# Stick-breaking attention two heads a step, the output projection by contraction tiles, and late buffers moved by 128 bytes

**Trace summary.** How to read it: one execution, slowest core, us unless ns; L and a number is a source line. 1 busy time by engine, 2 the same in 40 slices (tenths; PEclk the granted TensorE clock), 3 DMA queues, 4 the chain that set the end, 5 groups by cost and what they waited for, 6 DMA issues and landing times.

```text
span 1430.2 us, 22336 instructions
## 1 busy us (share of the span) xinstructions
PE 1388.9 (97%) x8333; PEld 1171.9 (82%) x8333; DVE 1074.6 (75%) x1233; ACT 858.5 (60%) x993; POOL 90.0 (6%) x126
## 2 busy tenths in 40 slices
PE   7999999999999999999999999999999999999995
PEld 7887788899997987878888888888888888888884
DVE  4477766755556642598888888898888888888987
ACT  4654444344443446367777777767777777767772
POOL 1353021000000003000000000000000000000000
PEclk9999999999999999999999999999999999999998
DMA  9530015776543510779899999999999999999991
GB/s 307 158 119 30 2 56 159 223 223 182 177 147 104 177 60 2 236 249 365 285 366 366 311 366 364 313 367 336 338 368 308 366 366 310 366 366 312 366 359 61
DMA packets 293712, 355.20 MB, mean 248 GB/s; under 512 B 7116, under 2 KB 266250, under 8 KB 293642
## 3 DMA queue, kind: packets, MB, share of 16 engines
q1 hardware_dynamic: 293642, 354.25, 74.2%
HBM read 353.17 MB, written 1.05 MB: 248 GB/s over the span
## 4 chain that ended last, share of the span: by engine, by line
PE 55%; DVE 1%; issue 0%; ACT 0%; DVEq 0%
PE bank L750 54%; PE bank L1407 1%; DVE bn L2242 0%; DVE x_tok L2260 0%; DVE x_tok L2494 0%; DVE x_tok L2265 0%; PE bank L1365 0%; DVE out_lo L2417 0%; ACT out_hi L1838 0%; DVE exp_ht_lo L1924 0%; DVE exp_h L2451 0%; ACT exp_ht_hi L1462 0%; DVE mean_var L2249 0%; DVE variance_eps L2251 0%; DVEq L2486 0%
## 5 line engine op out<-in xcount | busy, mean ns | idle before, releaser
L2347 DVE TENSOR_TENSOR exp_w_lo<-raw,exp_w_hi 128x2048 fp32r<-128x2048 f32 x264 | 599.8, 2290 | 72.7 <-ACT exp_w_hi L1462 70.7
L1462 ACT ACTIVATE exp_w_hi<-raw 128x2048 fp32r<-128x2048 f32 x264 | 498.8, 1911 | 19.1 <-PE bank L750 19.1
L750 PE MATMUL bank<-exp_w_hi,gathered_hi 128*128 128x512 f32 x704 | 285.6, 406 | 0.0
L750 PE MATMUL bank<-exp_w_lo,gathered_hi 128*128 128x512 f32 x704 | 277.5, 394 | 0.0
L750 PE MATMUL bank<-exp_w_hi,gathered_lo 128*128 128x512 f32 x704 | 277.4, 394 | 0.0
L1919 DVE TENSOR_TENSOR w_lo<-raw,w_hi 128x1024 fp32r<-128x1024 f32 x132 | 157.5, 1228 | 53.7 <-ACT w_hi L1462 53.2
L750 PEld LDWEIGHTS bank<-exp_w_hi,gathered_lo 128*128 128x128 f32 x704 | 132.5, 188 | 31.4
L750 PEld LDWEIGHTS bank<-exp_w_lo,gathered_hi 128*128 128x128 f32 x704 | 133.1, 189 | 27.0
L750 PEld LDWEIGHTS bank<-exp_w_hi,gathered_hi 128*128 128x128 f32 x704 | 132.5, 188 | 27.0
L750 PE MATMUL bank<-w_hi,operand_hi 128*128 128x256 f32 x528 | 149.2, 283 | 3.0 <-DVE x_tok L2235 1.6
L1462 ACT ACTIVATE w_hi<-raw 128x1024 fp32r<-128x1024 f32 x132 | 133.4, 1054 | 25.0 <-PE bank L750 20.1
(11 more groups left out here) (344 smaller groups left out, 1948.0 us busy)
## 6 DMA issues: line engine op xcount, KB each, us to landing
raw<-in_exp_gate_up SPq DMA_DIRECT2D x176, 1024.0 KB, 9.5
raw<-in_exp_down SPq DMA_DIRECT2D x88, 1024.0 KB, 11.5
raw<-in_ffn_gate_up SPq DMA_DIRECT2D x44, 512.0 KB, 5.2
raw<-in_a_w_in_first SPq DMA_DIRECT2D x11, 1024.0 KB, 5.4
raw<-in_ffn_down SPq DMA_DIRECT2D x22, 512.0 KB, 6.3
raw<-in_w_o SPq DMA_DIRECT2D x8, 1024.0 KB, 5.1
raw<-in_w_kv_shared SPq DMA_DIRECT2D x6, 1024.0 KB, 5.0
raw<-in_mem_kv SPq DMA_DIRECT2D x4, 1024.0 KB, 10.0
```

What stands on the lines that cost most here:

```text
L750: return nc.tensor.matmul(out, lhsT, rhs, start=start, stop=stop, skip_group_check=True)
L1462: return nc.scalar.activation(out, in_, ACT.Copy)
L2347: v.tensor_tensor(MWL[:, RING_AT[r], :], RAW[:, at:at + MPIECE], MWH[:, RING_AT[r], :].bitcast(F32), ALU.subtract).then_inc(lo_done, 1)
```

**Old kernel.**

| what | value |
|---|---|
| median of 3 runs | 1435.83 us (1432.74 to 1436.83) |
| the profiled execution, its own time | 1431.96 us |
| its span in the profile | 1430.2 us |
| TensorE busy (matmuls) | 1388.9 us, 97% |
| VectorE busy | 1074.6 us, 75% |
| ScalarE busy | 858.5 us, 60% |
| GpSimd busy | 90.0 us, 6% |
| gate and up matmuls of the experts, 512 columns | 3 groups of x704 |
| down matmuls of the experts, 512 columns | 3 groups of x352 |
| DMA | 355.20 MB, mean 248 GB/s |

**Computes.**

```python
def stick_breaking_attention(q, k, v):            # 12 heads of 64
    for blk in range(seq // Q_BLOCK):             # 2 blocks of 128 queries
        z = einsum('bqhd,bkhd->bhqk', q[block], k[:kv_len]) * scale
        causal = k_pos[None, :] < q_pos[:, None]
        log_1m = where(causal, log_sigmoid(-z), 0.0)
        log_rest = cumsum(log_1m, reverse=True) - log_1m
        wts = where(causal, exp(log_sigmoid(z) + log_rest), 0.0)
        outs.append(einsum('bhqk,bkhd->bqhd', wts, v[:kv_len]))

tok = stick_breaking_attention(q, k_sh, v_sh)     # 768 channels
mo  = memory_attention(q_mem, mem, mem_kv[1])     # 256 channels
x   = layer_norm(ALPHA * x + concat([tok, mo]) @ w_o[1])
x   = layer_norm(ALPHA * x + moe_swiglu(x))       # top 2 of 8 experts
```

**Change tried.**

- The attention works on two heads a step. Each pair has its own two adjacent PSUM banks, Abs, Exp, Ln and the softplus run over both heads in one instruction (768 elements a partition in place of 384), and TensorE alternates between the two heads within logits and outputs.
- The diagonal block's suffix sums are made in one matmul of 384 columns in place of one of 256 and one of 128.
- The first step of logits is put behind the last but one query slab, the second behind the last one.
- The output projection runs by contraction tiles, in the order in which these are made: memory channels and head pairs 0 and 1, later 2 and 3, at last 4 and 5, with four banks open at once and the outputs of pairs 4 and 5 between them.
- The address of `mem_keys`, a multiple of 256 bytes before, becomes 128 bytes past a multiple of 256, and all buffers placed behind it or at the same place move by 128 bytes with it: `mem_values`, `mem_out`, the softplus buffers, and in the expert part `out_hi/lo`, `gathered_hi/lo`, `dispatch` and the router's small tables.
- `weights_t` moves into the place of the memory keys and values.

```diff
@@ -131,8 +131,8 @@
             def __init__(self, at, limit):
                 self.at, self.limit = at, limit
 
-            def at_line(self, bytes_in=0):
-                self.at += (bytes_in - self.at) % 128
+            def at_line(self, bytes_in=0, line=128):
+                self.at += (bytes_in - self.at) % line
 
             def __call__(self, name, shape, dt=F32):
@@ -187,7 +187,7 @@
         BM = main("mid", [P, 2, TILES, NT])
         WM = main("w_mid", [P, TILES])
         SC = main("state_scale", [P, TILES])
-        main.at_line()
+        main.at_line(128, 256)
         mk_at = main.at
         MK = main("mem_keys", [P, 2, 2, T])
@@ -283,9 +283,9 @@
         QM1 = l1("q_mem1", [P, 2, T])
         l1t = Region(free_at, limit)
         MO = l1t("mem_out", [P, 2, T])
-        SPA = l1t("softplus_a", [P, 2, 3, P])
-        SP = l1t("softplus", [P, 3, 3, P])
-        WT = l1t("weights_t", [P, 2, 3, P])
+        SPA = l1t("softplus_a", [P, 2, 2, 3, P])
+        SP = l1t("softplus", [P, 2, 2, 3, P])
+        WT = Region(mk_at, free_at)("weights_t", [P, 2, 2, 3, P])
 
 
@@ -339,7 +339,8 @@
         RHI = ro("router_hi", [P, KT, 8], F32R)
         RLO = ro("router_lo", [P, KT, 8], F32R)
 
-        bank = [ctx.enter_context(nc.psum_tensor(f"bank{b}", [P, 512], F32)) for b in range(8)]
+        pair = [ctx.enter_context(nc.psum_tensor(f"banks{b}", [P, 2, 512], F32)) for b in range(4)]
+        bank = [pair[b // 2][:, b % 2, :] for b in range(8)]
 
 
...
@@ -565,7 +562,18 @@
             return bank[(0, 1, 2, 3, 7, 2)[i]]
 
         def w_o_bank(a):
+            if a >= 29:
+                return bank[2 + a - 29]
             return bank[3 if a == 17 else a % 2]
+
+        def z_bank(u, hd):
+            return bank[2 + 2 * (u % 3) + hd]
+
+        def z_pair(u):
+            return pair[1 + u % 3][:, :, 0:3 * P]
+
+        def so_bank(u):
+            return bank[u % 2]
 
         HALVES = (slice(0, HD), slice(HD, P))
...
@@ -1267,6 +1275,69 @@
                     last.then_inc(piece_used, 1)
 
 
+            def stick_out(u):
+
+                pe.wait_ge(stick_w, 2 * u + 2)
+                if u >= 2:
+                    pe.wait_ge(attn_lo, u - 1)
+                wt = lambda hd: WT[:, u % 2, hd, :, :].rearrange("p a c -> p (a c)")
+                value = lambda c, hd: VK[:, c, HD * (2 * u + hd):HD * (2 * u + hd) + HD]
+                for hd in range(2):
+                    mm(so_bank(u)[HALVES[hd], 0:T], value(0, hd), wt(hd)[:, 0:T], True, False)
+                for hd in range(2):
+                    last = mm(so_bank(u)[HALVES[hd], P:T], value(1, hd), wt(hd)[:, T:T + P], False, True)
+                last.then_inc(so_ready, 1)
+
+            def stick_logits(u):
+
+                pe.wait_ge(a_act, A_ACT[26 + u // 2])
+                if u == 0:
+                    wait_emptied(pe, "mo1", 1)
+                    wait_emptied(pe, "pt1", MEMH - 1)
+                if u >= 3:
+                    pe.wait_ge(stick_exp, u - 2)
+                for hd in range(2):
+                    mm(z_bank(u, hd)[:, 0:T], KC[HALVES[hd], u, 0:P], QC[HALVES[hd], u, :], True, False)
+                for hd in range(2):
+                    mm(z_bank(u, hd)[:, T:T + P], KC[HALVES[hd], u, P:T], QC[HALVES[hd], u, P:T], False, False)\
+                        .then_inc(z_ready, 1)
+
+            def stick_sums(u):
+
+                for hd in range(2):
+                    pe.wait_ge(stick_masked, 2 * u + hd + 1)
+                    sp_ = SP[:, u % 2, hd, :, :].rearrange("p a c -> p (a c)")
+                    mm(z_bank(u, hd)[:, 0:3 * P], NTRI[:, :], sp_, False, False)
+                for hd in range(2):
+                    sp_ = SP[:, u % 2, hd, :, :].rearrange("p a c -> p (a c)")
+                    mm(z_bank(u, hd)[:, P:T], NONE[:, :], sp_[:, T:T + P], False, True).then_inc(cs_ready, 1)
+
+            def stick_step(u):
+
+                if 4 <= u < TILES + 4:
+                    stick_out(u - 4)
+                if u < TILES:
+                    stick_logits(u)
+                if 2 <= u < TILES + 2:
+                    stick_sums(u - 2)
+
+            def joined_last(a, ks):
+
+                first = slabs[A_IDX[a]].first
+                for k in ks:
+                    if k < TILES:
+                        pe.wait_ge(attn_lo, k + 1)
+                    else:
+                        pe.wait_ge(mem_out_lo, 2)
+                    pe.wait_ge(lo_done, first + k // 4 + 1)
+                    wh = WH[:, (first + k // 4) % PIECES, :].rearrange("p (k c) -> p k c", k=4)
+                    wl = WL[:, (first + k // 4) % PIECES, :].rearrange("p (k c) -> p k c", k=4)
+                    for m in range(NT):
+                        cut = slice(P * m, P * m + P)
+                        last = product(w_o_bank(a)[:, T * m:T * m + T], TH[:, k, cut], TL[:, k, cut], wh[:, k % 4, :],
+                                       wl[:, k % 4, :], k == TILES and m == 0, False)
+                return last
+
             kept_warm(bank[0], 11)
             pe.wait_ge(ffn_out, 4)
             normed(1, "tr3")
@@ -1276,42 +1347,26 @@
                     pe.wait_ge(a_act, A_ACT[19])
                 if 0 <= a - MEM1 < MEMH + 2:
                     mem_step(1, QM1, a - MEM1)
-            pe.wait_ge(a_act, A_ACT[28])
-
-
-            for s in range(HEADS + 3):
-                if s < HEADS:
-                    h = s
-                    i, rows = h // 2, slice(HD * (h % 2), HD * (h % 2) + HD)
-                    wait_bank(pe, "z", h)
-                    b = use_bank("z", h)
-                    mm(b[:, 0:T], KC[rows, i, 0:P], QC[rows, i, :], True, False)
-                    mm(b[:, T:T + P], KC[rows, i, P:T], QC[rows, i, P:T], False, False).then_inc(misc_ready, 1)
-                if 2 <= s < HEADS + 2:
-                    h = s - 2
-                    b = use_bank("z", h)
-
-                    pe.wait_ge(stick_masked, h + 1)
-                    sp_ = SP[:, h % 3, :, :].rearrange("p a c -> p (a c)")
-                    mm(b[:, 0:T], NTRI[:, :], sp_[:, 0:T], False, False)
-                    mm(b[:, P:T], NONE[:, :], sp_[:, T:T + P], False, False)
-                    mm(b[:, T:T + P], NTRI[:, :], sp_[:, T:T + P], False, True).then_inc(cs_ready, 1)
-                if s >= 3:
-                    h = s - 3
-                    i, rows = h // 2, slice(HD * (h % 2), HD * (h % 2) + HD)
-                    if h % 2 == 0:
-                        wait_bank(pe, "so", i)
-                    b = use_bank("so", i)
-                    pe.wait_ge(stick_w, h + 1)
-                    wt = WT[:, h % 2, :, :].rearrange("p a c -> p (a c)")
-                    mm(b[rows, 0:T], VK[:, 0, HD * h:HD * h + HD], wt[:, 0:T], True, False)
-                    last = mm(b[rows, P:T], VK[:, 1, HD * h:HD * h + HD], wt[:, T:T + P], False, True)
-                    if h % 2:
-                        last.then_inc(misc_ready, 1)
-            wait_emptied(pe, "so", TILES - 1)
-            pe.wait_ge(mem_out_lo, 2)
-            for a in range(29, 33):
-                a_slab(a, False, TH, TL)
+                if a >= 27:
+                    stick_step(a - 27)
+
+            for u in range(2, TILES + 2):
+                stick_step(u)
+            joined_last(29, (6, 7, 0, 1))
+            stick_out(4)
+            joined_last(29, (2, 3)).then_inc(piece_used, 1)
+            joined_last(30, (6, 7, 0, 1))
+            stick_out(5)
+            joined_last(30, (2, 3))
+            joined_last(29, (4,))
+            joined_last(31, (6, 7, 0, 1, 2, 3))
+            joined_last(29, (5,)).then_inc(piece_used, 1)
+            joined_last(30, (4,)).then_inc(piece_used, 1)
+            joined_last(30, (5,)).then_inc(piece_used, 1)
+            joined_last(31, (4,)).then_inc(piece_used, 1)
+            joined_last(31, (5,)).then_inc(piece_used, 1)
+            joined_last(32, (6, 7, 0, 1, 2, 3)).then_inc(piece_used, 1)
+            joined_last(32, (4, 5)).then_inc(piece_used, 1)
 
             pe.wait_ge(a_dve, A_DVE[31])
             kept_warm(bank[1], 7)
@@ -1742,6 +1797,30 @@
                     nc.scalar.activation(FS[:, :, :], silu_view(bank[f % 2])[:, :, 0, :], ACT.Silu).then_inc(silu_ready, 1)
             split_to(slabs[A_IDX[19]].first + PIECES)
             normed(1, "tr3")
+            def stick_step(u):
+
+                if u < TILES:
+                    act.wait_ge(z_ready, 2 * u + 2)
+                    if u >= 2:
+                        act.wait_ge(stick_sp, u - 1)
+                    e = SPA[:, u % 2, :, :, :].rearrange("p q a c -> p (q a c)")
+                    link(nc.scalar.activation(SPA[:, u % 2, :, :, :].rearrange("p q a c -> p q (a c)"), z_pair(u), ACT.Abs))
+                    chained[0] += 1
+                    shrunk = chained[0]
+                    nc.scalar.activation(e, e, ACT.Exp, scale=-1.0).then_inc(act_chain, 1)
+                if 2 <= u < TILES + 2:
+                    h = u - 2
+                    if h >= 2:
```

(108 more changed lines are left out.)

**Outcome.** Faster: a run takes 1.3% less time than it did.

The changed kernel takes 1413.93 us (median of 4 runs, 1413.29 to 1414.74), against 1434.28 us for the kernel before (4 runs, 1429.92 to 1436.83). The ratio is 0.9865, with a 95% interval of [0.9847, 0.9884]: about 20 us less. I had forecast 1424 us, from 1417 to 1430.5. The two profiled executions took 1431.96 and 1414.15 us, so they lie 17.8 us apart; the other 2.5 us come from the spread of the kernel before.

The account below looks back on a forecast made before the run. TensorE was taken to bound the attention and the path to the end, with ScalarE pacing after the change; 13.5 us from the earlier projection less 1.5 us for two outputs left 12 us, giving 1424 us (1417 to 1430.5).

Parts of the forecast that it names:

- The step that failed: Late buffers, including the experts' operands: moving them by 128 bytes should change nothing.
- the way to a slower kernel: Experts' gate and up matmuls: some 2,100, each 10 ns longer, would cost 21 us, ending at 1445 us; slower had 0.05.
- TensorE's share of a pair: Attention: two interleaved heads need about 3.3 to 4.5 us of TensorE in place of 5.42.
- ScalarE's size: Attention: the four ScalarE functions over 768 elements take about 0.8 us each.
- the cadence: Attention: ScalarE then paces, and with the 0.38 us copy a pair costs about 3.5 us.
- The start of the projection: Attention's end: last suffix sums near 555.5, projection starting there instead of at 569, 13.5 us earlier.
- its length: Output projection: the two outputs still inside it cost 1.5 us, leaving 12 us of gain.

**Why the prediction was wrong.**

**The main cause of the outcome is two gains of about the same size, and I forecast one.** The attention change without the shift of the late buffers took 1422.43 us; the other 8.5 us are the shift, for which I had said that it should change nothing. With only the two buffers of gathered tokens put back on a multiple of 256 bytes, the changed kernel took 1422.36 us in place of 1413.93 us. That 1422.43 us is close to the 1424 us that I had given to the whole change is in part luck: I had taken 12 us off 1435.83 us, and beside it the kernel before took 1432.57 us, which makes 10.1 us, 1.7 us of them (an estimate, below) from a clock that I had not looked at.

**What the shift does.** The 2112 matmuls of the gate and up products load gathered tokens as the stationary operand and stream split weights as the moving one. They started 232.5 ns apart before and 228.4 ns apart after: 4.1 ns by 2112 is 8.7 us, and the time from the first to the last of those with the high parts fell by 8.8 us (790.7 to 781.9 us). TensorE works through these passes without a pause, so all of it reaches the end. The weights lie 128 bytes past a multiple of 256; the tokens lay on a multiple before and lie 128 past it now. It is not the tokens' own address that counts: with the tokens still 128 past a multiple of 256 and the weights moved onto one, the distance went back to 232.4 ns, and the down product's matmuls, whose two operands had moved together, stayed at 227.8 ns. In every placement tried, the experts' matmuls ran near 228 ns apart when the two operands lay alike modulo 256, and near 232.5 ns when they differed by 128. No kernel had them 256 apart, so the runs do not settle that 256 is the modulus. The Trainium skill, SBUF — State Buffer, section "Who interferes with whom", gives TensorE two independent read ports, one for the moving operand and one for the weight load; by that no placement of one against the other should cost time. These runs show a cost of 4.1 ns a matmul, and the measurement decides. What inside the memory makes it is not shown.

**The step that failed** is the sentence that the shift of the late buffers by 128 bytes should change nothing: a term of the sum put at nothing without a reason, which measured 8.5 us. I had even named these matmuls, as the way to a slower kernel: some 2,100 of them, 10 ns longer each. I treated the alignment as a thing that could only do harm, and did not look at the one comparison that the trace before offered. In it, matmuls of the same shape, with the same weights as moving operand, ran 228.0 ns apart with hidden tiles as stationary operand and 232.5 ns apart with gathered tokens. The two buffers lay 128 bytes apart modulo 256. That difference of 4.5 ns was the gain to be had.

**TensorE's share of a pair held.** I had estimated 3.3 to 4.5 us for a pair of heads in place of 5.42 us, because logits of neighbouring heads, on opposite halves of the array, overlap. A pair's logits took 0.85 us where one head's had taken 0.85 us, its outputs 0.81 us where one head's had taken 0.80 us; with suffix sums of 1.93 us that is 3.6 us. The Trainium skill, TensorE: Matmul & The Clock Gate, section "The mechanism", says that a weight load overlaps matmuls in flight when it goes to another row group; the logits' times agree with it.

**ScalarE's size held, the cadence nearly.** I had worked out about 0.8 us for each function over 768 elements; they took 0.81 to 0.84 us. Its first functions for the last three pairs started 3.48 and 3.91 us apart, where I had forecast 3.5; waits of 0.38 and 0.30 us for TensorE are in these steps.

**The start of the projection held, its length did not.** I had the last suffix sums near 555.5 us and measured 556.0; the projection started 12.7 us earlier than before (556.38 against 569.12 us), not 13.5. Inside it I had charged 1.5 us for the two outputs, but it grew by 3.8 us, from 21.9 to 25.7 us: the two outputs took 1.6 us and the changes between them and the products some 0.4 us, 107 of the 192 products stood 117.8 ns apart in place of 113.4 ns (0.5 us), and TensorE waited 1.1 us for the low parts of the last slab's weights and lost 0.2 us at that break. The wait comes from the order: the second of the first slab's two weight pieces is released only after the third slab's early tiles, so the piece of the last slab that takes its place is split late. So 12.7 less 3.8 makes 8.9 us of gain, where I had forecast 12. (Counted from the first write of layer 1's keys, which came 0.4 us later in the changed kernel's trace, it is 9.3 us.) With the projection done slab by slab behind all the outputs, the stretch from the last suffix sums to the projection's end took 25.1 us instead of 26.05, and the kernel 1413.12 us instead of 1413.93: the order by contraction tiles gives nothing and costs some 0.8 us ahead of the passes (130.6 against 129.9 us from the first write of the keys), and the gain ahead of the passes comes from the rest of the change (two heads an instruction, heads in turn on TensorE, the earlier start), which no run took apart.

**A part that I had left out.** In the kernel before, TensorE waited 2.1 us for the first softplus, and the granted clock was 0.87 and 0.96 of 2.4 GHz in the two 10 us slices from 530 to 550 us: part of them ran at 1.2 GHz. In the changed kernel both are 1.00, although it too has a wait of 1.8 us there. By my estimate that is 1.7 us of the gain (0.13 and 0.04 of 10 us each). With the shift alone the two slices stood at 0.92 and 0.74, 1.7 us more lost than in the kernel before. That is about as much as that kernel fell behind in this stretch (1.5 us), and would be one reason why it showed only 5.9 us in place of the 8.7 us or so by which its passes grew shorter. Why the clock stayed up in the changed kernel, and whether the waits had a part in it, was not tested.

**What to carry to other kernels.**

Where TensorE runs matmul behind matmul, compare the start distances of groups of the same shape that differ in one operand's buffer; a few ns between them point at the addresses, and it is worth trying to place stationary and moving operands alike modulo 256 bytes. A change of addresses is a term of its own in a forecast, and one run with the shift alone prices it. Pair heads of 64 so that neighbours use opposite halves of the array, and run the functions over both: that halved the time of logits and outputs per head here. An order that hides a drain has to be charged with what it delays: this one hid 1 us, held back a weight piece for 1.1 us and came out some 0.8 us behind the plain order.

**What the runs showed of the hardware that was not expected.**

- The distance between the experts' f32r matmuls of 512 columns is near 228 ns when both operands lie alike modulo 256 bytes and near 232.5 ns when they lie 128 bytes apart, in all seven kernels of this study and both directions of the difference. Only distances of 0 and 128 were tried. The weight load itself shows 188 ns in all of them.
- Matmuls on a contraction of 64 for two heads, issued in turn, took as long as those of one head: 0.85 us for the logits of a pair.
- Products of 256 columns with the same operands at the same addresses stood 113.4 ns apart throughout the projection in the kernel before and with the projection slab by slab, and 117.8 ns apart for 107 of 192 in the changed kernel. The cause is open.
- Around a wait of about 2 us at the start of the attention stage the granted clock differed from kernel to kernel (1.00 and 1.00; 0.87 and 0.96; 0.92 and 0.74 in two slices of 10 us), which comes to between 0 and 3.4 us.
